# Two diagonal tiles in a depthwise convolution, and statistics matmuls and residual adds issued one unit later

**Trace summary.** How to read it: one execution, slowest core, us unless ns; L and a number is a source line. 1 busy time by engine, 2 the same in 40 slices (tenths; PEclk the granted TensorE clock), 3 DMA queues, 4 the chain that set the end, 5 groups by cost and what they waited for, 6 DMA issues and landing times.

```text
span 3685.2 us, 44618 instructions; the slowest of 8 cores (3635.1 to 3685.2 us)
## 1 busy us (share of the span) xinstructions
PE 2595.9 (70%) x17098; PEld 1489.5 (40%) x17098; DVE 815.9 (22%) x1450; ACT 719.7 (20%) x1323; POOL 257.2 (7%) x487
## 2 busy tenths in 40 slices
PE   1159885662988787987646888758879766378885
PEld 0134553331544444443323544424434443245553
DVE  1022223113001133233341001142200242410013
ACT  0130422004000220241013001210344210210001
POOL 1000000100000000000000000100000000000010
PEclk9999888686999998999887999979865788789998
DMA  4949995991999888851854998889540318369995
GB/s 75 179 103 171 164 172 91 172 189 20 173 173 168 149 159 166 140 105 18 156 118 74 174 171 155 177 167 170 108 69 1 74 27 196 82 113 172 175 163 120
DMA packets 82622, 483.90 MB, mean 131 GB/s; under 512 B 11888, under 2 KB 16728, under 8 KB 36604
## 3 DMA queue, kind: packets, MB, share of 16 engines
q0 software_dynamic: 73776, 428.47, 67.9%
q1 hardware_dynamic: 8637, 52.57, 4.3%
HBM read 898.84 MB, written 15.98 MB: 248 GB/s over the span
## 4 chain that ended last, share of the span: by engine, by line
PE 47%; DMA 29%; DVE 8%; ACT 8%; issue 6%; ACTq 0%; DVEq 0%; POOL 0%; SPq 0%; POOLq 0%
DMA ring<-w 21%; PE ps L891 9%; PE ps L492 8%; PE ps L562 4%; PE ps L869 4%; PE ps L872 4%; PE ps L704 3%; PE ps L844 3%; PE ps L565 3%; DVE stats L378 3%; DMA ring<-wa 3%; DMA XR<-xin 2%; ACT uT L408 2%; DVE diag L697 2%; ACT tB L426 1%
## 5 line engine op out<-in xcount | busy, mean ns | idle before, releaser
L869 PE MATMUL ps<-uT,ring 128*128 128x384 bf16 x2112 | 372.7, 330 | 151.1 <-DMA ring<-w 76.0
L492 PE MATMUL ps<-uT,ring 128*128 128x512 bf16 (+1 forms) x1920 | 384.7, 363 | 82.5 <-DVE tA L498 59.4
L142 POOL DMA_DIRECT2D ring<-w x411 | 217.3, 530 | 2948.8 <-PE ps L872 733.5
L872 PE MATMUL ps<-uT,ring 128*128 128x384 bf16 x2112 | 365.4, 326 | 0.0
L891 PE MATMUL ps<-hT,ring 128*128 128x384 bf16 x2112 | 359.9, 331 | 4.4 <-DVE hT L876 3.0
L869 PEld LDWEIGHTS ps<-uT,ring 128*128 128x128 bf16 x2112 | 201.7, 99 | 315.9 <-issue 195.4
L492 PEld LDWEIGHTS ps<-uT,ring 128*128 128x128 bf16 x1920 | 188.9, 99 | 276.2 <-issue 98.6
L891 PEld LDWEIGHTS ps<-hT,ring 128*128 128x128 bf16 x2112 | 207.7, 99 | 143.6 <-issue 15.9
L872 PEld LDWEIGHTS ps<-uT,ring 128*128 128x128 bf16 x2112 | 207.0, 98 | 137.3 <-issue 1.2
L876 DVE TENSOR_TENSOR hT<-ps,tA 128x384 bf16<-128x384 f32 x132 | 73.6, 558 | 780.9 <-PE ps L872 771.1
L402 PE MATMUL ps<-identb,zt 128*128 128x128 bf16 x336 | 39.1, 309 | 245.1 <-ACT zt L388 245.0
(11 more groups left out here) (133 smaller groups left out, 2489.5 us busy)
## 6 DMA issues: line engine op xcount, KB each, us to landing
ring<-w POOLq DMA_DIRECT2D x267, 1024.0 KB, 17.3
ring<-w POOLq DMA_DIRECT2D x96, 704.0 KB, 10.1
ring<-wa POOLq DMA_DIRECT2D x48, 1024.0 KB, 19.7
ring<-w POOLq DMA_DIRECT2D x48, 512.0 KB, 9.3
xs<-xin SPq DMA_DIRECT2D x12, 1024.0 KB
lnG<-lngb SPq DMA_DIRECT2D x12, 1024.0 KB
XR<-xin SPq DMA_DIRECT2D x9, 1024.0 KB
y_main<-XR SPq DMA_DIRECT2D x9, 1024.0 KB
```

Of the source, the lines that this page charges most:

```text
L142: e.dma_start(out=out, in_=in_).then_inc(sem, 16)
L492: S.op("pe", lambda e, kc=kc: e.matmul(ps[b][:, 0:ncol], lhsT=rv[:, kc, c0:c0 + 128], rhs=uT[:, kc, col_lo:col_lo + ncol], start=(kc == 0) ...
L869: S.op("pe", lambda e, kc=kc: e.matmul(ps[bG][:, 0:NC_], lhsT=rv[:, kc, :], rhs=uT[:, kc, 128:512], start=(kc == 0), stop=(kc == 15)), rea ...
L872: S.op("pe", lambda e, kc=kc: e.matmul(ps[bU][:, 0:NC_], lhsT=rv[:, 16 + kc, :], rhs=uT[:, kc, 128:512], start=(kc == 0), stop=(kc == 15)) ...
```

**Timings so far.**

| what | before |
|---|---|
| time, median of 3 runs | 3743.25 us (3679.11 to 3961.13) |
| profiled execution: its time, its span on the slowest core | 3686.72 us, 3685.2 us |
| spans of the 8 cores | 3635.1 to 3685.2 us |
| granted TensorE clock, mean of each core | 0.880 to 0.890 |
| busy: TensorE matmul, VectorE, ScalarE, GpSimd | 2595.9, 815.9, 719.7, 257.2 us |
| share of 16 DMA engines taken by the weight queue | 67.9% |
| chain that ended last | TensorE 47%, DMA 29%, VectorE 8%, ScalarE 8%, issue 6% |

**Reference program.**

```python
# glu = glu_a * sigmoid(glu_b); 31-wide causal depthwise convolution, then LayerNorm over 1024 channels
conv_in = jnp.concatenate([conv_prev, glu], axis=1)
conv = jax.nn.silu(layer_norm(causal_depthwise(conv_in, w_dw, b_dw), cn_gain, cn_bias))
merged = sigmoid(gate_a) * (attn @ w_br_attn) + sigmoid(gate_b) * (conv @ w_br_conv)
mix = jnp.dot(merged, w_out)                                        # 2048 -> 2048
x = layer_norm(ALPHA * x + g1 * mix, ln1_gain, ln1_bias)
u2 = layer_norm(x) * (1 + sc2) + sh2
h = jax.nn.silu(jnp.dot(u2, w_ffn_gate)) * jnp.dot(u2, w_ffn_up)    # hidden 5632
x = layer_norm(ALPHA * x + g2 * jnp.dot(h, w_ffn_down), ln2_gain, ln2_bias)
```

**Change tried.** It has four parts. The diagonal tile becomes two, used in turn, and the convolution output is tracked per channel group. The two statistics matmuls of a group are issued after the convolution matmuls of the next group. The convolution state of the third pass is loaded in four pieces into two buffers, where it was one load. In s7 and s9 the transposes and residual adds of a chunk are issued after the matmuls and the gating of the next chunk. On the host, the angles of the rotary tables are worked out in float64.

```diff
-                    diag = TB_("diag", [128, 31, 128], BF16)
+                    diag2 = [TB_("diagA", [128, 31, 128], BF16), TB_("diagB", [128, 31, 128], BF16)]
...
-                        stl = TB_("stl", [120, 4, 1024], BF16)
-                        S.dma("pool", "wld", stl[:], stconv.rearrange("(q s) t c -> (s t) q c", q=4), writes=["stl"])
+                        stl = TB_("stl", [120, 2, 1024], BF16)
                         for q4 in range(4):
+                            S.dma("pool", "wld", stl[:, q4 % 2, :], stconv[q4 * 4:(q4 + 1) * 4].rearrange("s t c -> (s t) c"), writes=[("stl", q4 % 2)])
...
+                    pend5 = []
                     for i8 in range(8):
+                        diag = diag2[i8 % 2]
+                        dres = ("diag", i8 % 2)
...
-                             reads=["identf", "wdwT"], writes=["diag"])
+                             reads=["identf", "wdwT"], writes=[dres])
...
-                             reads=["cvT"], writes=[PS(b), "ycv"])
+                             reads=["cvT"], writes=[PS(b), ("ycv", i8)])
...
-                        S.op("pe", lambda e, i8=i8: e.matmul(ps[bS][:, 0:NC_], lhsT=onesf[:], rhs=ycv[:, i8, :], start=(i8 == 0), stop=(i8 == 7)),
-                             reads=["onesf", "ycv"], writes=[PS(bS)], signal=(i8 == 7))
-                        S.op("pe", lambda e, i8=i8, i=i: e.matmul(ps[bQ][:, 0:NC_], lhsT=onesf[:], rhs=tA[i][:, 0:NC_], start=(i8 == 0), stop=(i8 == 7)),
-                             reads=["onesf", ("tA", i)], writes=[PS(bQ)], signal=True)
+
+                        def stats_mm(i8=i8, i=i):
+                            S.op("pe", lambda e: e.matmul(ps[bS][:, 0:NC_], lhsT=onesf[:], rhs=ycv[:, i8, :], start=(i8 == 0), stop=(i8 == 7)),
+                                 reads=["onesf", ("ycv", i8)], writes=[PS(bS)], signal=(i8 == 7))
+                            S.op("pe", lambda e: e.matmul(ps[bQ][:, 0:NC_], lhsT=onesf[:], rhs=tA[i][:, 0:NC_], start=(i8 == 0), stop=(i8 == 7)),
+                                 reads=["onesf", ("tA", i)], writes=[PS(bQ)], signal=True)
+                        if pend5:
+                            pend5.pop(0)()
+                        pend5.append(stats_mm)
+                    while pend5:
+                        pend5.pop(0)()
...
                         gate_evac(b, tB[i], ("tB", i), 2, j, NC_, has_s)
-                        resid_add(XR, tB[i], ("tB", i), j, NT)
-
+                        if pend7:
+                            pend7.pop(0)()
+                        pend7.append(lambda i=i, j=j: resid_add(XR, tB[i], ("tB", i), j, NT))
...
                     gate_evac(b, tB[i], ("tB", i), 5, j, NC_, has_s)
-                    resid_add(XR, tB[i], ("tB", i), j, NT)
-
+                    if pend9:
+                        pend9.pop(0)()
+                    pend9.append(lambda i=i, j=j: resid_add(XR, tB[i], ("tB", i), j, NT))
```

More of the change, by code:

```diff
@@ L672, in run_pass @@
                     ycv = TB_("ycv", [128, 8, 384])
-                    diag = TB_("diag", [128, 31, 128], BF16)
+                    diag2 = [TB_("diagA", [128, 31, 128], BF16), TB_("diagB", [128, 31, 128], BF16)]
                     cm = TB_("cm", [128, 384])
                     cr = TB_("cr", [128, 384])
-                    S.fence(["ycv", "diag", "cm", "cr", "gs", "stl"])
+                    S.fence([("ycv", 0), ("ycv", 1), ("ycv", 2), ("ycv", 3), ("ycv", 4), ("ycv", 5), ("ycv", 6), ("ycv", 7), ("diag", 0), ("diag", 1), "cm", "cr", "gs", ("stl", 0), ("stl", 1)])
                     if has_s:
                         gs = TB_("gs", [128, 8, 16, 38], BF16)
-                        stl = TB_("stl", [120, 4, 1024], BF16)
-                        S.dma("pool", "wld", stl[:], stconv.rearrange("(q s) t c -> (s t) q c", q=4), writes=["stl"])
+                        stl = TB_("stl", [120, 2, 1024], BF16)
                         for q4 in range(4):
+                            S.dma("pool", "wld", stl[:, q4 % 2, :], stconv[q4 * 4:(q4 + 1) * 4].rearrange("s t c -> (s t) c"), writes=[("stl", q4 % 2)])
                             b = nb()
@@ L684, in run_pass @@
                             for i8 in range(8):
-                                S.op("pe", lambda e, i8=i8, pv=pv, q4=q4: e.transpose(out=pv[:, i8 * 120:(i8 + 1) * 120], in_=stl[:, q4, i8 * 128:(i8 + 1) * 128],
+                                S.op("pe", lambda e, i8=i8, pv=pv, q4=q4: e.transpose(out=pv[:, i8 * 120:(i8 + 1) * 120], in_=stl[:, q4 % 2, i8 * 128:(i8 + 1) * 128],
                                                                                 identity=identb[0:120, 0:120]),
-                                     reads=["stl", "identb"], writes=[PS(b)], signal=(i8 == 7))
+                                     reads=[("stl", q4 % 2), "identb"], writes=[PS(b)], signal=(i8 == 7))
                             for i8 in range(8):
@@ L695, in run_pass @@
                     bS, bQ = 6, 7
+                    pend5 = []
                     for i8 in range(8):
-                        S.op("dve", lambda e, i8=i8: e.tensor_tensor(out=diag[:], in0=identf[:].unsqueeze(1).to_broadcast([128, 31, 128]),
+                        diag = diag2[i8 % 2]
+                        dres = ("diag", i8 % 2)
+                        S.op("dve", lambda e, i8=i8, diag=diag: e.tensor_tensor(out=diag[:], in0=identf[:].unsqueeze(1).to_broadcast([128, 31, 128]),
                                                                      in1=wdwT[:, i8, :].unsqueeze(2).to_broadcast([128, 31, 128]), op=ALU.mult),
-                             reads=["identf", "wdwT"], writes=["diag"])
+                             reads=["identf", "wdwT"], writes=[dres])
                         drain_gates(1)
@@ L703, in run_pass @@
                         for j in range(31):
-                            S.op("pe", lambda e, j=j, i8=i8, b=b: e.matmul(ps[b][:, 0:npc], lhsT=diag[:, j, :], rhs=gluT[:, i8, 98 + j:98 + j + npc],
+                            S.op("pe", lambda e, j=j, i8=i8, b=b, diag=diag: e.matmul(ps[b][:, 0:npc], lhsT=diag[:, j, :], rhs=gluT[:, i8, 98 + j:98 + j + npc],
                                                                       start=(j == 0), stop=(j == 30)),
-                                 reads=["diag", "gluT"], writes=[PS(b)], signal=(j == 30 and not has_s))
+                                 reads=[dres, "gluT"], writes=[PS(b)], signal=(j == 30 and not has_s))
@@ L707, in run_pass @@
                         if has_s:
                             for j in range(31):
-                                S.op("pe", lambda e, j=j, i8=i8, b=b: e.matmul(ps[b][:, npc:npc + 128], lhsT=diag[:, j, :], rhs=gs[:, i8, :, j:j + 8],
+                                S.op("pe", lambda e, j=j, i8=i8, b=b, diag=diag: e.matmul(ps[b][:, npc:npc + 128], lhsT=diag[:, j, :], rhs=gs[:, i8, :, j:j + 8],
                                                                           start=False, stop=(j == 30), skip_group_check=True),
-                                     reads=["diag", "gs"], writes=[PS(b)], signal=(j == 30))
+                                     reads=[dres, "gs"], writes=[PS(b)], signal=(j == 30))
@@ L712, in run_pass @@
                         S.op("act", lambda e, i8=i8, b=b: e.activation(out=ycv[:, i8, :], in_=ps[b][:, 0:NC_], func=AF.Identity, bias=cvT[:, i8, 0:1], scale=1.0),
-                             reads=["cvT"], writes=[PS(b), "ycv"])
+                             reads=["cvT"], writes=[PS(b), ("ycv", i8)])
                         i = tmpi()
                         S.op("act", lambda e, i8=i8, i=i: e.activation(out=tA[i][:, 0:NC_], in_=ycv[:, i8, :], func=AF.Square),
-                             reads=["ycv"], writes=[("tA", i)])
@@ L717, in run_pass @@
-                        S.op("pe", lambda e, i8=i8: e.matmul(ps[bS][:, 0:NC_], lhsT=onesf[:], rhs=ycv[:, i8, :], start=(i8 == 0), stop=(i8 == 7)),
-                             reads=["onesf", "ycv"], writes=[PS(bS)], signal=(i8 == 7))
-                        S.op("pe", lambda e, i8=i8, i=i: e.matmul(ps[bQ][:, 0:NC_], lhsT=onesf[:], rhs=tA[i][:, 0:NC_], start=(i8 == 0), stop=(i8 == 7)),
-                             reads=["onesf", ("tA", i)], writes=[PS(bQ)], signal=True)
+                             reads=[("ycv", i8)], writes=[("tA", i)])
@@ L730, in run_pass @@
                         S.op("dve", lambda e, i8=i8: e.tensor_tensor(out=ycv[:, i8, :], in0=ycv[:, i8, :], in1=cm[:], op=ALU.subtract),
-                             reads=["cm"], writes=["ycv"])
+                             reads=["cm"], writes=[("ycv", i8)])
                         S.op("dve", lambda e, i8=i8: e.tensor_tensor(out=ycv[:, i8, :], in0=ycv[:, i8, :], in1=cr[:], op=ALU.mult),
-                             reads=["cr"], writes=["ycv"])
+                             reads=["cr"], writes=[("ycv", i8)])
                         S.op("act", lambda e, i8=i8: e.activation(out=convT[:, i8, :], in_=ycv[:, i8, :], func=AF.Silu,
```

(22 more changed lines are left out.)

**Effect.** The kernel now needs 4.4% less time.

The kernel takes 3526.47 us (median of 10 runs, 3515.46 to 3621.93) where the kernel before takes 3699.57 us (10 runs, 3669.84 to 3961.13). The ratio is 0.956, with a 95% interval of 0.9531 to 0.959: about 160 us less.

The account below looks back on a forecast made before the run. Where the change acts, TensorE was taken to be held up by short hand-offs to other engines. 52 + 70 - 10 = 112 us off 3,687 us gave 3,575, put at 3,585 us for returning ring waits; range 3,530 to 3,665 us.

Parts of the forecast that it names:

- The convolution's waits: Convolution stage: second buffer and deferral remove TensorE's waits for diagonals (30.7 us) and before statistics (21.3 us), up to 52 us.
- Tracking the convolution output per channel group: Convolution output: the prediction gave it no term; it credited only a second buffer and the deferral, up to 52 us.
- The state load in four pieces: State load, cut in four with two buffers: last two pieces wait for transposes; its 10.3 us wait may double, costing 10 us.
- The residual adds: Two residual stages: next chunk's matmuls hide 116.2 us of transpose waits behind gated copies; some 70 us counted as gained.
- what the weight transfers leave: Last stage: DMA share already 0.86 in first pass, 0.93 in last, so at most 14% and 7% of a stretch kept.
- more room: Output projection: more room than the last stage, since its blocks need less transfer per matmul; no separate size given.
- The strongest way to the other side: Residual stages paced by weight transfers: nearly all 116 us returns, only convolution's 42 us stay; about 3,645 us; within 2% had 0.23.
- another 10: Whole kernel: likeliest time put a little above the summed 3,575 us, at 3,585 us, for ring waits that return.

**Why the prediction had the direction right and the gain too small.**

The forecast was a gain of some 100 us (3,585 us); measured were about 160 us (3526.47 us, ratio 0.956, interval 0.9531 to 0.959). The main cause is the one forecast: TensorE no longer waits for short hand-offs to VectorE and ScalarE in the convolution and in the two residual stages. On the slowest cores its idle time for the diagonals and before the statistics matmuls fell from 52.0 to 0.5 us, and that of the transposes behind the gated copies from 116.2 to 6.4 us. One such hand-off, the normalisation ahead of the merge, was not forecast. Read by stages, convolution and merge became 87.6 us shorter and the output projection and FFN down 81.2 us; all other stages moved by less than 3 us each.

Point by point:

- **The convolution's waits, forecast at 52 us: right.** With the second diagonal tile alone, the convolution became 31.3 us shorter, and its wait for diagonals fell from 30.7 to 0.5 us. The deferred statistics account for some 25 us more, by difference. The two terms could be added only because both changes came together: with the deferral but one diagonal tile, the wait for diagonals rose from 30.7 to 42.7 us and the stage gained only 4.2 us over the tracking alone.
- **Tracking the convolution output per channel group, forecast at nothing: this is the step that failed.** The prediction said that a second buffer and the deferral take the waits off, and summed two rows; it passed over the new names for the output's parts. Those names end a false dependency: VectorE had normalised a group only after ScalarE was done with another one. With this alone the kernel ran at 0.9924 of the time before (0.9888 to 0.996), 28.5 us by the stages. 18.1 of these are the wait of the merge's matmuls for the normalised convolution in the first two passes, 47.3 us before and 29.2 after; another 9.1 are the same wait in the third pass, 23.4 us before and 14.3 after. Both waits stood in the profile before.
- **The state load in four pieces, forecast to cost 10 us: wrong in sign, small in size.** The last two pieces do wait for transposes, but TensorE's idle time for the state did not double: it was 9.8 to 12.3 us on the eight cores and is 10.3 to 12.9. On core 7 one load took 9.9 us to land and a piece takes 4.4, and the time from the first issue to the last copy out of the state went from 23.2 us (2859.7 to 2882.9) to 17.2 us (2772.3 to 2789.5); over the eight cores it went from 21.2 to 23.8 us down to 17.0 to 18.4. The Trainium skill, "Perfetto Trace Analysis", section "DMA Optimizations", says that splitting a transfer into smaller ones may let some of them start sooner. The trace agrees in what follows the transfer: on core 7 the first transpose of the state starts 4.1 us after the first issue, where it was 10.0.
- **The residual adds, forecast at 70 of 116 us: the mechanism right, the share a little low.** With only these deferred the kernel ran at 0.9745 (0.9697 to 0.9793), 82.6 us by the stages. The prediction held both stages to what the weight transfers leave. That is true of FFN down, which became 26.6 us shorter while ring waits rose from 1.3 to 20.3 us: with half of its weights left out, the stage became another 30.9 us shorter and the ring waits went. The output projection became 54.6 us shorter; what stays there is mostly the wait for the load of the residual itself, 27.1 us on its matmuls where it was 17.3, and 10.7 us for weights. That it had more room was right, but not for the reason given, less transfer per matmul: both stages load 32 KB of weights for a matmul (1024 KB for 32, 704 KB for 22), and over the output projection's matmuls the DMA share on core 7 is now 0.96 to 1.01, where it was 0.76 to 0.87. What the trace shows, on core 7 in the first pass, is that four of its eight weight loads were issued before its first matmul (713.45 to 721.25 us, first matmul at 723.40), which is all that the ring of four buffers holds, and FFN down has 32 loads. Whether this gave it the room no run tests.
- **The strongest way to the other side, 3,645 us, did not occur**: it took both residual stages to be paced by transfers. In FFN down weight transfers took back a part of the gain; the output projection waits for weights 10.7 us where it did 7.9.

Added up, 56 us for tile and statistics, 28.5 for the tracking and 82.6 for the residual adds make 167 us. The forecast's 52, 0, 70 and the 10 us of cost made 112, and then another 10 were taken off for ring waits, though the 70 had already been held down for them. So of the 55 us between 112 and 167, some 28 are the tracking, 13 the residual adds, 10 the cost that did not come and 4 the convolution.

What the runs do not settle is how much of the convolution's gain is clock. On the slowest cores the mean of its matmuls fell from 320 to 308 ns and their busy time from 118.6 to 111.8 us. On cores 4 to 7 TensorE was busy for 226.0 us of this stage before and is for 211.8 now, so some 14 of the stage's 66.4 us are busy time and the rest is idle time; no kernel separated the clock's part from that of matmuls that now overlap without a gap.

**What to carry to other kernels.**

Before a change of buffers is priced, read its bookkeeping too: a name split into parts can remove a wait, and a wait for the whole can show in the profile as two engines taking turns, as VectorE and ScalarE did here at 2.25 us a group against 1.13. Two waits in one loop add up only if removing one doesn't lengthen the other; look at which instruction would be waited for next. Hiding a hand-off behind the next unit's matmuls paid here until the weights' transfers set the pace, and that limit is to be taken stage by stage.

**What was not expected of the hardware.**

The attention of the sample tokens, a run of small matmuls in the third pass, is at different clocks on the cores of one execution. Of the kernel before, core 7 and then core 3 (the columns of the windows above):

```profile
2760.00:2820.00 60.00, 56.78 (x569) 31.00 (x567) 4.85 (x6) 31.45 (x72) 0.00 (x0) 0.81 0.00 1
```

```profile
2760.00:2820.00 60.00, 58.45 (x480) 29.12 (x476) 2.88 (x4) 24.79 (x60) 0.00 (x0) 0.56 0.00 1
```

Core 3 has a granted clock of 0.56, near the 1.2 GHz level, with TensorE busy for 58.45 of 60 us, and does 480 matmuls where core 7 does 569. In the 60 us before, core 3 was at 0.59 and busy for 48.18 us, core 7 at 0.56 and busy for 39.87. Projection and attention of that pass take 484.9 us on core 3 and 461.8 on core 7. After the change cores 5 and 7 are at 0.56 for 60 us of it (2660 to 2720 us; 474.4 and 473.8 us for both stages), and core 7 is the slowest core. So single cores can differ by more than the smaller parts of this change are worth, and a part is better read from its own stage on several cores.
